# Setup, index and first norm of a two-layer prompt-and-decode model in one block

**Trace summary.** The page is one execution under the profiler, slowest core; times in us unless marked ns, Lnnn a source line. Parts: engine busy times, 40 slices in busy tenths (PEclk is TensorE's granted clock), DMA queues, the critical chain, the costliest instruction groups (busy, mean ns, idle before and its releaser), DMA issues. The chain is left out here.

```text
span 3383.0 us, 51359 instructions
## 1 busy us (share of the span) xinstructions
PE 3002.4 (89%) x19609; PEld 2852.4 (84%) x19609; DVE 1524.6 (45%) x3275; ACT 960.0 (28%) x1714; POOL 833.7 (25%) x636
## 2 busy tenths in 40 slices
PE   6798888544999979999999999956879999999999
PEld 3797888424999669999999999925869999999998
DVE  4154775362777543441441443175652541341441
ACT  2222444413555323211120223035633211111111
POOL 1312444231211113222222223152203222222121
PEclk7898999755899979999999999967879999999999
DMA  3413544005000431111111111100011111111112
GB/s 104 117 39 92 153 148 123 15 10 160 1 2 1 168 116 45 44 43 50 50 41 52 44 46 48 34 14 26 1 47 45 38 50 50 44 42 52 44 47 74
DMA packets 270295, 195.90 MB, mean 58 GB/s; under 512 B 56596, under 2 KB 260462, under 8 KB 263583
## 3 DMA queue, kind: packets, MB, share of 16 engines
q1 hardware_dynamic: 262486, 143.06, 14.8%
q0 software_dynamic: 6912, 50.33, 4.2%
q10 hardware_dynamic: 733, 0.30, 0.0%
HBM read 173.49 MB, written 24.39 MB: 58 GB/s over the span
## 5 line engine op out<-in xcount | busy, mean ns | idle before, releaser
L556 PE MATMUL ps<-xf_hi,w_hi 128*128 128x344 f32 x2352 | 756.5, 322 | 9.9 <-POOL w_lo L547 9.9
L558 PE MATMUL ps<-xf_hi,w_lo 128*128 128x344 f32 x2352 | 752.9, 320 | 0.0
L557 PE MATMUL ps<-xf_lo,w_hi 128*128 128x344 f32 x2352 | 752.2, 320 | 0.0
L547 POOL TENSOR_TENSOR w_lo<-w_raw,w_hi 128x1024 fp32r<-128x1024 f32 (+1 forms) x162 | 384.9, 2376 | 1476.0 <-ACT w_hi L543 1476.0
L556 PEld LDWEIGHTS ps<-xf_hi,w_hi 128*128 128x128 f32 x2352 | 443.3, 188 | 11.3 <-issue 11.2
L557 PEld LDWEIGHTS ps<-xf_lo,w_hi 128*128 128x128 f32 x2352 | 443.3, 188 | 0.7 <-issue 0.7
L558 PEld LDWEIGHTS ps<-xf_hi,w_lo 128*128 128x128 f32 x2352 | 443.2, 188 | 0.0
L556 PE MATMUL ps<-hid_hi,w_hi 128*128 128x344 f32 x1056 | 339.4, 321 | 0.0
L558 PE MATMUL ps<-hid_hi,w_lo 128*128 128x344 f32 x1056 | 337.6, 320 | 0.0
L557 PE MATMUL ps<-hid_lo,w_hi 128*128 128x344 f32 x1056 | 336.9, 319 | 0.0
L543 ACT CAST w_hi<-w_raw 128x1024 fp32r<-128x1024 f32 (+1 forms) x162 | 165.6, 1022 | 386.6 <-PE ps L558 384.0
(11 more groups left out here) (531 smaller groups left out, 5620.5 us busy)
## 6 DMA issues: line engine op xcount, KB each, us to landing
w_raw<-in_ffn_w_up_dram SPq DMA_DIRECT2D x44, 512.0 KB, 3.8
w_raw<-in_ffn_w_gate_dram SPq DMA_DIRECT2D x44, 512.0 KB
w_raw<-in_ffn_w_down_dram SPq DMA_DIRECT2D x32, 448.0 KB, 3.6
w_raw<-in_ffn_w_down_dram SPq DMA_DIRECT2D x16, 512.0 KB, 3.9
w_raw<-in_a_w_in_dram SPq DMA_DIRECT2D x14, 512.0 KB, 4.2
w_raw<-in_c_w_in_dram SPq DMA_DIRECT2D x10, 512.0 KB, 4.0
residual<-hT SPq DMA_DIRECT2D x1, 4128.0 KB
hT<-residual SPq DMA_DIRECT2D x1, 4128.0 KB, 16.7
```

What stands on the lines that cost most here:

```text
L547: pool.tensor_tensor(self.parts.lo[:, slot, 0:kt, :], self.raw[:, slot, 0:kt, :], self.parts.hi[:, slot, 0:kt, :].bitcast(F32), ALU.subtra ...
L556: pe.matmul(psum, w_hi, x_hi, start=(a == 0), stop=False)
L557: pe.matmul(psum, w_hi, x_lo, start=False, stop=False)
L558: ins = pe.matmul(psum, w_lo, x_hi, start=False, stop=(a == kt - 1))
```

**Timings so far.**

| | before |
|---|---|
| median of 3 runs | 3387.08 us |
| profiled execution, its own time | 3384.78 us |
| its span | 3383.0 us |
| TensorE busy, matmul | 3002.4 us (89%) |
| VectorE / ScalarE / GpSimd busy | 1524.6 / 960.0 / 833.7 us |
| granted TensorE clock, 26.20 to 51.30 us | 0.57 |
| granted TensorE clock, 56.20 to 94.00 us | 0.77 |
| granted TensorE clock, 150 to 200 us | 1.00 |

**Task.**

```python
def rms_norm(x, g):
    xf = x.astype(jnp.float32)
    y = xf * lax.rsqrt(jnp.mean(xf * xf, axis=-1, keepdims=True) + EPS)
    return (y * g.astype(jnp.float32)).astype(x.dtype)
...
        xp = rms_norm(hp, norm_mix[layer])
        xs = rms_norm(hs, norm_mix[layer])
        if layer % 2 == 0:
            qp, kcp, vcp, ksp, vsp, kwp, vwp, gp, up = nsa_s5_inputs(xp, a_w_in[i], nsa_q_gain[i], nsa_k_gain[i])
...
    q, kc, vc, ks, vs, kw, vw, gl, u = jnp.split(xn @ w_in, cuts, axis=-1)
```

**Patch.** Setup, index and first norm become one block, `stage_front`. The mean squares are taken from the token rows, one number per row, and both the plain and the scaled rows are turned by TensorE; ScalarE writes the high part with the gain, VectorE the low part from the same bank. Only the gain rows that this norm needs are loaded there; the other 16 row loads and their turning move into the side work of the projection. The Toeplitz table is made once for 16 heads and written by one DMA that repeats each row 128 times; its end is awaited in the projection. The first weight tiles are requested behind the rows, and tile 0 is split in the block.

```diff
+def stage_front(k, w, xs, idx, ring):
...
+    jobs = [(kind, h, f) for h in range(2) for kind in ("plain", "normed") for f in range(KD)]
+    jobs += [("plain", 2, 0), ("normed", 2, 0)]
+    order = {job: n for n, job in enumerate(jobs)}
+    s_zero, s_ident, s_tab1, s_head, s_tab, s_rep, s_g, s_pg = (k.sem(n) for n in (
...
+    with nc.Block() as block:
+        @block.gpsimd
...
+            ring.low(pool, 0, 0, KD)
+        @block.sync
+        def _(sp):
+            for t in range(TT):
+                sp.dma_start(xt[:, t, :], i["x_prompt"][0, t * P:(t + 1) * P, :]).then_inc(s_x[t], 16)
+            sp.dma_start(w.xt_s, i["x_sample"].rearrange("b s d -> (b s) d")).then_inc(s_x[TT], 16)
+            ring.first.start(sp)
+            sp.dma_start(k.sink[:, 0, :], i["c_sinks"].broadcast_to([P, CHD])).then_inc(s_bc, 16)
+            sp.dma_start(k.sink[:, 1, :], i["rel_bias"][31:32, :].broadcast_to([P, CHD])).then_inc(s_bc, 16)
+            sp.wait_ge(s_te, 1)
+            sp.dma_start(k.d_toep, bc(w.toep[:, 0:1], [[0, P], [1, 384]])).then_inc(k.s_toep, 16)
+            sp.wait_ge(s_bc, 32)
+        @block.scalar
+        def _(act):
+            act.dma_start(w.gains[:, :], i["norm_mix"].rearrange("l (a b) -> (l a) b", b=P)).then_inc(s_g, 16)
+            act.dma_start(w.pti[:, :], i["page_table"]).then_inc(s_pg, 16)
+            act.dma_start(w.ex[:, :, :], i["index_onehot"][0:NPAGE + 1, 0:2 * P].rearrange("a (h p) -> a h p", h=2)).then_inc(s_pg, 16)
+            act.wait_ge(s_tab1, 1)
+            act.dma_start(k.tab[0:32, :], i["rel_bias"]).then_inc(s_tab, 16)
+            act.dma_start(oh[:, :], i["bucket_onehot"]).then_inc(s_tab, 16)
+            def squares(t):
+                act.wait_ge(s_x[t], 16)
+                act.activation(w.junk, xt[:, t, :], ACT.Square, accum_out=w.ss[:, t:t + 1]).then_inc(s_ss, 1)
+                act.wait_ge(s_ss, t + 1)
+            for h in range(2):
+                for t in halves[h]:
+                    squares(t)
+                if h == 1:
+                    act.wait_ge(s_x[TT], 16)
+                    act.activation(w.junk[32:32 + NB, :], w.xt_s, ACT.Square, accum_out=w.ss[32:32 + NB, TT:TT + 1]).then_inc(s_ss, 1)
+                act.wait_ge(s_ss, (4, TT + 1)[h])
+                act.activation(w.rstd[:, 4 * h:4 * h + 4], w.ss[:, 4 * h:4 * h + 4], ACT.Sqrt, bias=k.eps[:, :],
+                               scale=1.0 / D).then_inc(s_root, 1)
+            act.activation(w.rstd[32:32 + NB, TT:TT + 1], w.ss[32:32 + NB, TT:TT + 1], ACT.Sqrt, bias=k.eps[32:32 + NB, :],
+                           scale=1.0 / D).then_inc(s_root, 1)
+            for h in range(2):
+                for f in range(1, KD, 2):
+                    plain_out(act, f, h)
+                if h == 1:
+                    act.wait_ge(ring.s_in[0], 16)
+                    act.copy(ring.parts.hi[:, 0, :, :], ring.raw[:, 0, :, :]).then_inc(ring.s_hi, 1)
+                for f in range(KD):
+                    n = order["normed", h, f]
+                    act.wait_ge(s_tr, n + 1)
+                    act.activation(xs.hi[:, f, h * 512:h * 512 + 512], k.ps[:, n % 6, :], ACT.Copy,
+                                   scale=k.cols[:, C_MIX + f:C_MIX + f + 1]).then_inc(s_hi, 1)
+            act.wait_ge(s_gs, 1)
+            act.copy(xs.hi[:, :, T:TA], w.gs[:, :, :]).then_inc(s_hi, 1)
+        @block.vector
+        def _(dve):
...
+            dve.wait_ge(s_misc, 1)
+            dve.tensor_copy(k.cols[:, C_MIX:C_MIX + 16], k.ps[:, 6, 0:16]).then_inc(s_mc, 1)
...
+            dve.wait_ge(s_misc, 4)
+            dve.tensor_copy(w.toep[:, :], k.ps[0:CHD, 6, 0:384]).then_inc(s_te, 1)
+            def normed(h):
+                dve.wait_ge(s_root, h + 1)
+                dve.reciprocal(w.rstd[:, 4 * h:4 * h + 4], w.rstd[:, 4 * h:4 * h + 4]).then_inc(s_rec, 1)
+                dve.wait_ge(s_rec, h + 1)
+                for t in halves[h]:
+                    dve.tensor_scalar(xn[:, t, :], xt[:, t, :], w.rstd[:, t:t + 1], None, ALU.mult).then_inc(s_xn, 1)
+            def low(f, h):
+                n = order["normed", h, f]
+                dve.wait_ge(s_hi, h * KD + f + 1)
+                hs = slice(h * 512, h * 512 + 512)
+                dve.scalar_tensor_tensor(out=xs.lo[:, f, hs], in0=k.ps[:, n % 6, :], scalar=k.cols[:, C_MIX + f:C_MIX + f + 1],
+                                         in1=xs.hi[:, f, hs].bitcast(F32), op0=ALU.mult, op1=ALU.subtract).then_inc(s_out[0], 1)
+            normed(0)
+            for f in range(0, KD, 2):
+                plain_out(dve, f, 0)
+            normed(1)
+            dve.wait_ge(s_root, 3)
+            dve.reciprocal(w.rstd[32:32 + NB, TT:TT + 1], w.rstd[32:32 + NB, TT:TT + 1]).then_inc(s_rec, 1)
+            dve.wait_ge(s_rec, 3)
+            dve.tensor_scalar(w.xn_s, w.xt_s, w.rstd[32:32 + NB, TT:TT + 1], None, ALU.mult).then_inc(s_xn, 1)
+            dve.wait_ge(s_mc, 5)
+            for f in range(KD):
+                low(f, 0)
+            for f in range(0, KD, 2):
+                plain_out(dve, f, 1)
+            for f in range(KD):
+                low(f, 1)
+            plain_out(dve, 0, 2)
+            n = order["normed", 2, 0]
+            dve.wait_ge(s_tr, n + 1)
+            dve.tensor_tensor(w.gs[:, :, :], k.ps[:, n % 6, 0:KD * NB].rearrange("p (f b) -> p f b", b=NB),
+                              bc(k.cols[:, C_MIX:C_MIX + 1], [[1, KD], [0, NB]]), ALU.mult).then_inc(s_gs, 1)
+            dve.wait_ge(s_hi, 2 * KD + 1)
+            dve.tensor_tensor(xs.lo[:, :, T:TA], w.gs[:, :, :], xs.hi[:, :, T:TA].bitcast(F32), ALU.subtract)
+            dve.wait_ge(s_misc, 5)
+            dve.tensor_copy(k.b_win[:, :], k.ps[0:64, 7, :])
+            dve.wait_ge(s_misc, 6)
+            dve.tensor_copy(k.b_swa[:, :], k.ps[:, 6, 0:P])
+            dve.tensor_copy(k.b_sel[:, :], k.ps[0:64, 6, P:P + 129])
+        @block.tensor
+        def _(pe):
...
+            pe.matmul(k.ps[0:CHD, 6, 0:384], k.tab[:, :], oh[:, O_TOEP:O_TOEP + 384], start=True, stop=True).then_inc(s_misc, 1)
+            for n, (kind, h, f) in enumerate(jobs):
+                if n >= 6:
+                    pe.wait_ge(*outs(n - 6))
+                bank = k.ps[:, n % 6, :]
...
+                    src = (xt, xn)[kind == "normed"]
+                    if f == 0 and kind == "normed":
+                        pe.wait_ge(s_xn, 4 * h + 4)
+                    for a, t in enumerate(halves[h]):
+                        if f == 0 and kind == "plain":
+                            pe.wait_ge(s_x[t], 16)
+                        ins = pe.transpose(bank[:, a * P:(a + 1) * P], src[:, t, f * P:(f + 1) * P], k.ident[:, :])
+                ins.then_inc(s_tr, 1)
+            pe.wait_ge(s_rep, 2 * NB)
+            pe.wait_ge(s_mc, 5)
+            pe.matmul(k.ps[0:64, 7, :], w.tabs[:, :, :], oh[:, O_WIN:O_WIN + 512], start=True, stop=True).then_inc(s_misc, 1)
+            pe.wait_ge(s_te, 1)
+            pe.matmul(k.ps[:, 6, 0:P], w.tabc[:, :, :], oh[:, O_SWA:O_SWA + P], start=True, stop=True)
+            pe.matmul(k.ps[0:64, 6, P:P + 129], w.tabs[:, :, :], oh[:, O_SEL:O_SEL + 129],
+                      start=True, stop=True).then_inc(s_misc, 1)
...
-def stage_linear(k, w, kt, tiles, xs, put, first, side=None):
+def stage_linear(k, w, kt, tiles, xs, put, first=None, side=None, ring=None):
...
-        ring = WeightRing(k, st, first, kt)
+        split = int(ring is not None)
+        ring = ring or WeightRing(k, st, first, kt)
...
-                for m, (c0, width) in enumerate(tiles):
+                for m, (c0, width) in list(enumerate(tiles))[split:]:
...
-                ring.high(act, 0, 0, 0, kt, tiles[0][1])
+                if not split:
+                    ring.high(act, 0, 0, 0, kt, tiles[0][1])
...
-        self.row_loads = row_loads = []
+        self.row_loads = row_loads = [
+            (rows[0:16, 0, :], i["norm_mix"].rearrange("l (a b) -> (l a) b", b=P)),
+            (rows[16:32, 0, :], i["norm_ffn"].rearrange("l (a b) -> (l a) b", b=P)),
+            (rows[32:36, 0, :], i["s5_d"].rearrange("l (a b) -> (l a) b", b=P)),
+            (rows[36:40, 0, :], i["s5_b_glu"].rearrange("l (a b) -> (l a) b", b=P)),
+            (rows[40:84, 0, :], i["ffn_conv_b"].rearrange("l (a b) -> (l a) b", b=P)),
+            (rows[88:120, 0, :], i["nsa_cmp_pos"].rearrange("l k (a s) d -> (l k a) (s d)", s=2)),
+            (rows[0:66, 1, :], i["ffn_conv_w"][0].rearrange("w (a b) -> (w a) b", b=P)),
+            (rows[0:66, 2, :], i["ffn_conv_w"][1].rearrange("w (a b) -> (w a) b", b=P))]
+        for n, name in enumerate(("nsa_q_gain", "nsa_k_gain", "c_q_gain", "c_k_gain")):
+            for half in range(2):
+                row_loads.append((rows[84 + n:85 + n, 0, half * HD:half * HD + HD], i[name]))
         for n, name in enumerate(("s5_a_re", "s5_a_im")):
...
         self.cin.spill(sp)
         sp.wait_ge(s_b, 80)
+        sp.wait_ge(self.k.s_toep, 16)
...
         pe.wait_ge(s_rows, 16 * len(row_loads))
```

(188 more changed lines are left out.)

59 lines of the change are left out of this document (removed).

**After the run.** Faster: a run takes 1.3% less time than it did.

| | before | after |
|---|---|---|
| median of 4 runs (one more of before) | 3387.79 us | 3344.62 us (3342.0 to 3344.86) |
| ratio, 95% interval | | 0.9874 [0.9859, 0.989] |
| span of the profiled execution | 3383.0 us | 3342.6 us |
| projection's block starts (first load on SyncE) | 99.48 us | 39.93 us |
| first product | 103.17 us | 40.05 us |

A forecast was written before the change was run, and what follows sets the result against it. The chain of blocks before the first product, not TensorE's arithmetic, was taken as the bound there. Saving 49.5 us in front and giving back 6.4 us leaves 43 us, so 3344 us, range 3334 to 3355 us.

The forecast's parts named there:

- the main reason: Before the first product at 103.17 us TensorE's arithmetic limits nothing; the whole chain of blocks there is on the path.
- the shift: From the third product, forecast at 93 us, 43 us sooner, TensorE was to carry this gain to the kernel's end.
- the length of the new block: Merged first block: 16 us for rows plus 33.5 us, so the next block begins near 50 us, 49.5 us saved.
- row scaling: New block, VectorE's queue after the rows are in: 5 us of scaling rows left.
- low parts: New block, VectorE: 16 low parts at 0.8 us each, 13 us.
- samples and bias tables: New block, VectorE: 4 us for both together.
- the plain banks: New block, VectorE: 8 bank copies at 0.69 us each, 5.5 us.
- waits: New block: some 6 us for engines waiting on each other and for TensorE at a low clock.
- what is given back: Projection, SyncE: 16 more row loads ahead of residual store and third weight tile, 6.3 us, entered as 6.4 us.
- The tile: Projection's third weight tile: the engines already waited for it, with the third product 36.5 us after SyncE's start.
- A claim that held only for the sum: Before the projection: 16 paced table stores and the index block behind them counted as removed; no separate size given.
- The rival: New block: 32 banks in single round trips of 2.7 us take 86 us, giving 3397 us; slower had chance 0.015.

**Why the prediction was right, with two steps that missed.**

**The time was right.** 3344 us was forecast in 3334 to 3355 us, and 3344.62 us was measured. The direction, the place and the main reason held: everything ahead of the first product was on the path, and the projection, bound by TensorE from its third tile on, carried the shift to its own end. The main cause is that the work in front of the projection now ends at 39.9 us instead of 99.5 us. Two parts of about the same size make it up. With the norm undone alone, the projection ended at 268.89 us instead of 246.21 us: the norm on token rows is worth 22.7 us there. With only the single Toeplitz write and early index loads put into the old kernel, it ended at 269.12 us instead of 292.16 us: 23.0 us. Their sum is the 46.0 us measured but for 0.2 us. The rest of the change (one block, the early split of the first tile, the moved row loads) started the projection 6.3 us sooner (75.64 against 69.29 us) and lost it again by the third product.

**First step that missed: the length of the new block.** It was put at 49.5 us, as a sum of 33.5 us for VectorE's queue behind the last row at 16 us. It took 39.7 us, so 59.6 us were saved at that point and not 49.5 us. The order of the engines was right, the sizes were not: 3.4 us of row scaling were left (5 forecast), low parts took 10.7 us (13), samples and bias tables 2.8 us (4), the plain banks 5.2 us (5.5), and waits 1.6 us where 6 us had been set aside for gaps and a low clock. The granted clock was 0.97 in this stretch (13.20 to 39.70 us), near the 2.4 GHz level, with TensorE busy 21.9 of 26.5 us.

**Second step that missed: what is given back.** Sixteen more row loads, in the side work between the second and the third product and on SyncE's queue ahead of the residual store and the third weight tile, were to cost 6.4 us, by the usual time of an issue (0.79 us for two makes 6.3 us, which the sum took as 6.4). The tile was the right wait. But the third product came 50.55 us after the projection's start instead of 36.5 us, so 14.1 us were given back. Of these, 11.5 us are the tile, which ScalarE split 39.82 us after the block's start instead of 28.29 us: the 16 loads took 12.4 us to issue, 7.75 us of it in two that were held up by the Toeplitz write, still running until 49.4 us (15.69 + 33.7). The loads behind them took 0.9 us less than before. The other 2.5 us are the turns of the side work, with three more of them and one more copy. They ran at a granted clock of 0.50, the 1.2 GHz level, after TensorE had idled 16.75 us; before, the turns came after an idle of 1.43 us and at 0.99. With the third tile's request moved to the front the same turns came after an idle of 0.54 us, at 0.97, and the way from them to the third product was 1.7 us shorter (6.88 against 8.60 us); the added work is thus the other 0.8 us. The price of the 16 issues was itself about right: with the old norm behind the new block, where the write was over by then, they took 5.7 us. What was put at nothing is the write that still ran.

That the tile's place in the queue is what is given back was shown by moving its request alone to the front: the third product began at 72.80 us instead of 90.48 us and the kernel took 3321.26 us. That the hold-up is the write was shown by writing as many bytes from 128 partitions instead of 16, so that it was over before the loads: the two issues fell from 4.40 and 3.35 us to 0.41 and 0.32 us. Issuing the write from ScalarE's queue left them at 4.30 and 3.76 us, so it isn't that write and loads share a queue.

**The two misses nearly cancel, and that is luck.** 49.5 - 6.4 = 43.1 us was the forecast, 59.6 - 14.1 = 45.5 us the measurement at the third product. From there the shift was to stay whole; in the profiled executions it was 46.0 us at the projection's end and 40.4 us in the span, a loss that was put at nothing and that brought the time nearer to the forecast. The close hit says less for the steps than it seems to.

**A claim that held only for the sum.** The prediction counted the 16 Toeplitz stores of the old kernel, each of which waited for a copy, and the index block behind them as removed together. They can't be taken one by one: with the single write alone the old kernel went from 3389.09 to 3395.86 us (ratio 1.0019 [1.0006, 1.0033]), as the index loads behind the write were there only at 62.3 us. The change escapes this because its merged block requests the index ahead of the write.

**The rival** (each bank a lone round trip between the engines, taken at 2.7 us) did not come near: 34 banks passed between 13.2 and 35.9 us, 0.67 us each. The kernel uses six banks in turn, and VectorE was busy 24.2 of 26.5 us; no run varied the number of banks.

**Open.** Of the 46.0 us at the projection's end, 43.0 us are left at the end of the first feed-forward and 40.4 us in the span. Stages that the change doesn't touch run some microseconds longer or shorter in each kernel of this study, and no run was made to find why. With the single write alone, the profiled execution was 9.4 us later at the projection's end and 20.4 us later in the span.

**What to carry to other kernels.**

When setup blocks are merged, write down what each queue will hold at the block's end, and who needs the first thing behind it: here a slow DMA whose end nobody needed yet held up row loads, and through them the weight tile that TensorE needed. Request what the critical engine needs next ahead of bulk stores and side loads; this one move was worth 17.3 us at the projection's end. A part that loses alone can win with another, so test the parts together before one is dropped.
